# The expert layer of a decoder step: a dense product over all experts in place of a gather of the chosen rows

## The chip, the cores and the metric

The kernel runs on one core of a Trainium2 chip. The metric is device time in microseconds. TensorE (PE in the profile, with its weight loads as PEld) multiplies matrices, VectorE (DVE), ScalarE (ACT) and GpSimd (POOL) work on elements, and SyncE (SP) mostly issues DMAs; each engine runs its own instruction stream, and they meet at semaphores.

## The reference

One layer of a decoder for 1024 prompt tokens and 8 x 8 new tokens, in fp32, width 1024. The front is a combined projection, three branches (a gated local branch, stick-breaking attention over the prompt or over paged caches, attention to a memory), a gated merge and a layer norm. Then comes the expert layer, which the change is about:

```
q = x @ wq                                  # 8 heads, 2 halves of 128
s1, i1 = top_k(q[..., 0, :] . subkeys, 16)  # of 128 keys each
s2, i2 = top_k(q[..., 1, :] . subkeys, 16)
top, sel = top_k(s1[:, None] + s2[None, :], 16)
idx = i1 * 128 + i2 of the 16 selected pairs    # of 16384 experts
g = softmax(top)
hid = u_tab[idx] . x                        # 8 heads x 16 experts per token
y = sum(g * gelu(hid) * v_tab[idx])
x = layer_norm(alpha * x + y)
```

Each expert is one row of 1024 numbers in u_tab and one in v_tab, 64 MB a table.

## The kernel before, in words

Tokens are handled in nine tiles of 128: eight of the prompt, and one with the 64 new tokens (held twice). `GROUPS` (L1897) splits them into groups of 2, 3 and 4 tiles. `build` (L1905) runs the front group by group. `front` (L1929) calls, in this order, `project` (L172), `local_branches` (L297), `attend_prompt` (L503), `attend_sample` (L1042, last group only) and `merge`, which is `gated_sum` (L750), `mix_and_norm` (L866) and `route` (L964). After each, `Gate.close` (L96) makes SyncE, TensorE, ScalarE and VectorE meet. Weights are streamed again for each group. The stages of the front hand their results on through scratch tensors in DRAM; `route` leaves the key scores of each tile in `scores`.

The expert layer is the class `Peer`. GpSimd's stream (`gather`, L1553) runs beside everything else: it loads the scores of a tile, and for each token row and each of the 128 chosen experts it issues one indirect DMA for the row of u_tab and one for that of v_tab (L1566), four choices to a unit, double-buffered. VectorE finds the choices (`TopK`, L1327: rounds of max, index and replace), and for each choice runs one pass over 128x1024 for the dot product (`dot`, L1770) and one to add the weighted row to y (`add`, L1787); ScalarE does the gelu for four choices at a time (L1670). GpSimd may load a new row only when VectorE has used the buffer.

In the order written out by hand, groups 1 and 2 of the front take steps of this as background: `Background` (L139) gives each place in a stage of the front a share of `Peer.vector` and `Peer.scalar` steps for the tiles whose scores exist. Group 0 has no background. What remains after the last group runs in `Peer.rest` (L1861) with nothing beside it. The last tile's 64 tokens are in it twice, each half with half the choices.

## Time and profile before

| | us |
|---|---|
| median of 3 runs | 5381.53 |
| lowest, highest | 5363.47, 5388.33 |
| span of the profiled execution | 5402.9 |
| TensorE busy | 2721.0 |
| VectorE busy | 3707.4 |
| GpSimd busy | 2823.9 |
| ScalarE busy | 1161.2 |
| moved by DMA | 1579.69 MB |

The page gives no time of the profiled execution besides its span, which runs from the first to the last instruction; it is 0.4% over the median. How to read it: the busy times are shares of the whole span, and the stages have different limits, so the views by window and by line come next. In the rows, a duration follows a start time; "x16" counts instructions; what stands in brackets is the engine's idle time before them and what ended it. Matmuls are pipelined and their records overlap at the ends, so rates are taken from counts in a full window or from start to start.

### The profile page before, as it was taken

What the parts mean: (1) busy time and instruction counts of PE and PEld (TensorE: products, weight loads), DVE (VectorE), ACT (ScalarE), POOL (GpSimd) and SP (SyncE); (2) the same over time, 40 slices, a digit from 0 to 9 for tenths busy, and PEclk for the clock granted to TensorE, in tenths of its full rate; (3) what the DMA queues carried; (4) which work ended last, traced back from release to release, by engine and by line L of the source; (5) the groups of instructions that cost most, each with busy time, mean ns of one, the idle gap of its engine ahead of it and who ended that gap; (6) DMA issues with size and microseconds to landing.
All of it is one profiled execution on the core that took longest, in us unless ns stands there. A gap on an engine that the chain in (4) does not pass through costs nothing. (4 is left out here: it accounts for less than half of the span.)

```text
span 5402.9 us, 37933 instructions
## 1 busy us (share of the span) xinstructions
PE 2721.0 (50%) x8368; PEld 1492.2 (28%) x8368; DVE 3707.4 (69%) x6451; ACT 1161.2 (21%) x1815; POOL 2823.9 (52%) x2473
## 2 busy tenths in 40 slices
PE   8578883449877944558888879772000000000000
PEld 6466542335443423432323234331000000000000
DVE  0211487877677978965555568677988788788876
ACT  0330101662110114863333312110000000000000
POOL 0000076545455765433333346565777777777776
PEclk9689995669988965778888889886555555555555
DMA  5244498779889997679888889896888988988887
GB/s 208 83 144 154 170 414 318 246 270 349 329 340 367 393 346 253 200 241 342 323 330 319 304 309 388 329 382 243 295 294 292 332 292 290 325 309 290 309 305 268
DMA packets 468235, 1579.69 MB, mean 292 GB/s; under 512 B 53815, under 2 KB 113259, under 8 KB 451566
## 3 DMA queue, kind: packets, MB, share of 16 engines
q0 software_dynamic: 314960, 1151.48, 59.7%
q1 hardware_dynamic: 122558, 377.48, 18.7%
q10 hardware_dynamic: 30560, 49.03, 2.5%
q8 instruction: 50, 0.82, 0.1%
q14 instruction: 107, 0.88, 0.1%
HBM read 1526.55 MB, written 50.99 MB: 292 GB/s over the span
## 5 line engine op out<-in xcount | busy, mean ns | idle before, releaser
L1566 POOL DMA_INDIRECT peer_urow<-in_peer_u,peer_staged x1088 | 1370.8, 1260 | 1434.3 <-DVE peer_urow L1770 1023.3
L1787 DVE SCALAR_TENSOR_TENSOR peer_y<-peer_vrow,peer_coef,peer_y 128x1024 f32<-128x1024 f32 x1088 | 1396.3, 1283 | 149.6 <-DMA peer_vrow<-in_peer_v,peer_staged 140.8
L1566 POOL DMA_INDIRECT peer_vrow<-in_peer_v,peer_staged x1088 | 1284.6, 1181 | 380.0 <-issue 335.0
L1770 DVE SCALAR_TENSOR_TENSOR peer_urow<-peer_urow,peer_x 128x1024 f32<-128x1024 f32 x1088 | 1327.6, 1220 | 198.4 <-DMA peer_urow<-in_peer_u,peer_staged 157.7
L1670 ACT ACTIVATE peer_coef<-peer_hid 128x4 f32<-128x4 f32 x272 | 55.8, 205 | 2436.1 <-DVE peer_urow L1770 2434.7
L243 PE MATMUL pr_b<-pr_xT,pr_w 128*128 128x256 f32 (+2 forms) x1152 | 387.4, 500 | 94.5 <-DMA pr_xT<-in_xT 72.8
L814 PE MATMUL gs_gp<-gs_xT,gs_w 128*128 128x256 f32 (+2 forms) x1152 | 391.2, 494 | 46.5 <-DMA gs_w<-in_w_gate 46.5
L1561 POOL DMA_DIRECT2D peer_score<-scratch_scores x9 | 5.0, 555 | 663.3 <-SPq L1965 658.0
L243 PEld LDWEIGHTS pr_b<-pr_xT,pr_w 128*128 128x128 f32 x1152 | 225.1, 196 | 255.3 <-issue 170.5
L814 PEld LDWEIGHTS gs_gp<-gs_xT,gs_w 128*128 128x128 f32 x1152 | 223.3, 194 | 202.1 <-issue 141.7
L1213 PE MATMUL sa_z<-sa_kc,sa_qpad 128*64 128x512 f32 x512 | 257.7, 662 | 37.7 <-DMA sa_kc<-in_cache_k 37.7
L824 PE MATMUL gs_bp<-gs_brT,gs_w 128*128 128x256 f32 (+2 forms) x768 | 265.3, 494 | 18.9 <-DMA gs_brT<-scratch_mT 13.9
L1003 PE MATMUL rt_b<-mg_zT,rt_w 128*128 128x256 f32 (+2 forms) x768 | 255.0, 496 | 31.9 <-DMA rt_w<-in_w_q 31.9
L1202 PE MATMUL sa_o<-sa_vc,sa_aT 128*64 128x512 f32 x512 | 228.3, 599 | 15.1 <-ACT sa_aT L1311 15.1
L594 PE MATMUL at_aTp<-at_ident,at_soft 128*128 128x128 f32 x288 | 71.0, 371 | 236.3 <-ACT at_soft L669 236.3
L243 PE MATMUL pr_b<-pr_w,pr_xT 128*128 128x512 f32 x432 | 186.4, 593 | 2.3 <-ACT pr_st L284 2.3
L1003 PEld LDWEIGHTS rt_b<-mg_zT,rt_w 128*128 128x128 f32 x768 | 149.5, 195 | 136.8 <-issue 63.8
L824 PEld LDWEIGHTS gs_bp<-gs_brT,gs_w 128*128 128x128 f32 x768 | 147.4, 193 | 126.2 <-issue 79.8
L922 PE MATMUL mx_mp<-mx_w,mg_zT 128*128 128x512 f32 x288 | 137.2, 639 | 57.4 <-DMA mx_w<-in_w_out 50.3
L1583 POOL COPY peer_staged<-peer_index 128x4 uint32 (+1 forms) x272 | 157.6, 579 | 2.2 <-POOL peer_index L1600 1.0
L434 DVE BATCH_NORM_STATS2 lb_stats<-lb_gv 128x6 f32<-128x512 f32 x9 | 6.2, 685 | 207.8 <-DMA lb_uT<-scratch_uT 207.8
L1776 DVE TENSOR_TENSOR peer_coef<-peer_coef,peer_share 128x4 f32<-128x4 f32 x272 | 43.6, 160 | 151.1 <-ACT peer_coef L1670 80.0
(200 smaller groups left out, 3840.0 us busy)
## 6 DMA issues: line engine op xcount, KB each, us to landing
sa_kc<-in_cache_k SPq DMA_DIRECT2D x128, 512.0 KB, 8.3
sa_vc<-in_cache_v SPq DMA_DIRECT2D x128, 512.0 KB, 7.4
pr_w<-in_w_in SPq DMA_DIRECT2D x27, 2048.0 KB, 10.7
gs_w<-in_w_gate SPq DMA_DIRECT2D x36, 1024.0 KB, 8.2
rt_w<-in_w_q SPq DMA_DIRECT2D x24, 1024.0 KB, 8.0
peer_urow<-in_peer_u,peer_staged POOLq DMA_INDIRECT x1088, 6.1
peer_vrow<-in_peer_v,peer_staged POOLq DMA_INDIRECT x1088, 6.2
gs_w<-in_w_br SPq DMA_DIRECT2D x24, 512.0 KB, 6.6
```

The lines of the kernel that those rows point to most:

```text
L243: last = pe.matmul(out, lhsT(k), rhs(k), start=k == 0, stop=k == KD - 1)
L594: last = pe.transpose(aT_ps[k % 2][:, j:j + P], soft[k % RING][:, j:j + P], ident[:])
L814: last = pe.matmul(gate_ps[j % 2][:, 0:n], wbuf[ug % 3][:, k, mf * P:(mf + 1) * P], xT[:, k, c0:c0 + n], start=k == 0, stop=k == KD - 1)
L824: last = pe.matmul(branch_ps[j % 2][:, 0:n], wbuf[ub % 3][:, k, mf * P:(mf + 1) * P], brT[:, KOFF[b] + k, c0:c0 + n], start=k == 0, stop=k ...
L922: last = pe.matmul(mix_ps[j % 4][:], zT[:, k, n * P:(n + 1) * P], w[:, c, k, :], start=k == 0, stop=k == KD - 1)
L1003: last = pe.matmul(bank[j % 4][:, 0:n], wbuf[u % 3][:, k, b * P:(b + 1) * P], xT[:, k, c0:c0 + n], start=k == 0, stop=k == KD - 1)
L1202: last = pe.matmul(o_ps[:, hf * 512:(hf + 1) * 512], aT[s][:, k * R:(k + 1) * R], vc[s][:, k, hf * 512:(hf + 1) * 512], start=False, stop= ...
L1213: last = pe.matmul(z[s][:], qpad[:, h * R:(h + 1) * R], kc[s][:, :, h * P:(h + 1) * P], start=h == 0, stop=h == HEADS - 1)
L1566: pool.indirect_dma_start(out=rows[b][:], out_offset=None, in_=dr[table], in_offset=bass.IndirectOffsetOnAxis(ap=self.staged[slot][:, k:k ...
L1583: pool.tensor_copy(self.staged[s][:], self.index[:, bass.ds((i * self.BLOCK + s) * ROWS, ROWS)])\
L1770: v.scalar_tensor_tensor(out=self.urow[b][:], in0=self.urow[b][:], scalar=1.0, in1=self.x1[:], op0=ALU.mult, op1=ALU.mult, accum_out=self. ...
L1787: v.scalar_tensor_tensor(out=self.y[:], in0=self.vrow[b][:], scalar=self.coef[:, col:col + 1], in1=self.y[:], op0=ALU.mult, op1=ALU.add).t ...
```

## The change

The tables are no longer gathered. All 16384 experts are computed for all tokens. In a host-side layout, block b of the 128 blocks holds the experts whose second index is b, one per partition by the first index. For a pass of up to three tiles (384, 384 and 320 tokens) and each block, TensorE forms `hid` (experts x tokens, 8 products over the width), ScalarE takes the gelu, VectorE multiplies by the block's weights, and TensorE adds the product with the block of v_tab into y, which stays in six banks of PSUM for the whole pass. Both tables are read once per pass, three times in all.

The weights of a token over the 128 x 128 experts are mostly zero. They come from `Prep`: the selection as before, then the first index, second index and share of each choice are transposed (one item), and for each group of four tokens VectorE compares them with an iota (two operations per token) and TensorE multiplies the two one-hot matrices of each token, which gives that token's 128 x 128 weights (one item per four tokens). ScalarE copies the bank out, and GpSimd's queue stores 32 tokens at a time to the scratch `grown`.

The front runs in two groups, of 3 and 6 tiles. The first has no background. In the second, `project` takes the selection of tiles 0 to 2 and `gated_sum` their one-hot items; all other stages have none. The selection and items of tiles 3 to 8 run in the loop of the experts, at steps written out by hand. `route` also stores the transposed x1 (`x1T`). The rounds of `TopK` are otherwise as they were.

```diff
-        self.peer.scalar(act, self.steps(stage, i, places), self.limit)
+        if stage == "project":
+            self.prep.scalar_pick(act, self.tiles, self.share(self.prep.picks_of(self.tiles), i, places))
+        elif stage == "sum" and i >= 2:
+            self.prep.scalar_spread(act, self.share(len(self.tiles) * ITEMS, i - 2, places - 2))
     def vector(self, v, stage, i, places):
-        self.peer.vector(v, self.steps(stage, i, places), self.limit)
+        if stage == "project":
+            self.prep.vector_pick(v, self.tiles, self.share(self.prep.picks_of(self.tiles), i, places))
+        elif stage == "sum" and i >= 1 and i < places - 1:
+            self.prep.vector_spread(v, self.share(len(self.tiles) * ITEMS, i - 1, places - 2))
+    def tensor(self, pe, stage, i, places):
+        if stage == "sum" and i >= 2:
+            self.prep.tensor_spread(pe, self.share(len(self.tiles) * ITEMS, i - 2, places - 2))
...
+        dr["bank"] = ph.ps("grow", [P, 512])
...
+                bg.tensor(pe, "sum", j + 1, len(jobs) + 1)
...
+                if u == 4:
+                    sp.dma_start(dr["x1T"][:, :, tile0 * P:tile0 * P + T], xT[:]).then_inc(xT_stored, 16)
+            sp.wait_ge(xT_stored, 16)
...
-            pool.indirect_dma_start(
-                out=rows[b][:], out_offset=None, in_=dr[table],
-                in_offset=bass.IndirectOffsetOnAxis(ap=self.staged[slot][:, k:k + 1], axis=0)
-            ).then_inc(loaded[b], 16)
...
+        for _ in range(items):
+            n, r = divmod(self.v_at, ITEMS)
+            if r:
+                g = GROUPS_OF * n + r - 1
+                turned, one, two = self.turned[n % 2], self.first[g % 2], self.second[g % 2]
+                if r == 1:
+                    v.wait_ge(self.emptied, self.item(n, 0) + 1)
+                if g >= 2:
+                    m, q = divmod(g - 2, GROUPS_OF)
+                    v.wait_ge(self.filled, self.item(m, q + 1) + 1)
+                for i in range(GROUP):
+                    t = GROUP * (r - 1) + i
+                    v.tensor_scalar(one[:, i, :], self.iota[:], turned[:, 0, t:t + 1], None, ALU.is_equal)
+                    last = v.tensor_scalar(two[:, i, :], self.iota[:], turned[:, 1, t:t + 1], turned[:, 2, t:t + 1],
+                                           ALU.is_equal, ALU.mult)
+                last.then_inc(self.spread, 1)
+            self.v_at += 1
...
+        for _ in range(items):
+            n, r = divmod(self.pe_at, ITEMS)
+            if self.pe_at:
+                pe.wait_ge(self.emptied, self.pe_at)
+            if r == 0:
+                pe.wait_ge(self.shared, self.SH * n + 4)
+                for i in range(3):
+                    last = pe.transpose(bank[:, i * P:(i + 1) * P], self.picks[n % self.RING][:, i, :], self.ident[:])
+            else:
+                g = GROUPS_OF * n + r - 1
+                pe.wait_ge(self.spread, g + 1)
+                for i in range(GROUP):
+                    last = pe.matmul(bank[:, i * P:(i + 1) * P], self.first[g % 2][:, i, :], self.second[g % 2][:, i, :],
+                                     start=True, stop=True)
+            last.then_inc(self.filled, 1)
+            self.pe_at += 1
...
+        for _ in range(items):
+            n, r = divmod(self.a_at, ITEMS)
+            act.wait_ge(self.filled, self.a_at + 1)
+            if r == 0:
+                if n >= 2:
+                    act.wait_ge(self.spread, GROUPS_OF * (n - 1))
+                act.activation(self.turned[n % 2][:].rearrange("p a t -> p (a t)"), bank[:, 0:3 * P],
+                               ACT.Copy).then_inc(self.emptied, 1)
+            else:
+                g = GROUPS_OF * n + r - 1
+                q, at = divmod(g * GROUP, QUART)
+                if at == 0 and q >= 2:
+                    act.wait_ge(self.g_stored[q % 2], 16 * (q // 2))
+                act.activation(self.stage[q % 2][:, :, at:at + GROUP].rearrange("p j t -> p t j"),
+                               bank[:].rearrange("p (t j) -> p t j", t=GROUP), ACT.Copy).then_inc(self.emptied, 1)
+            self.a_at += 1
...
+            def load_score(n):
+                pool.wait_ge(self.tile_ready, n + 1)
+                if n:
+                    pool.wait_ge(self.picked, self.KSTEP * n)
+                pool.dma_start(self.score[:].rearrange("p a n -> p (a n)"),
+                               self.dr["scores"][n]).then_inc(self.score_loaded, 16)
+            def store(n):
+                for q in range(P // QUART * n, P // QUART * n + quarters[n]):
+                    m, r = divmod(per * q + per - 1, GROUPS_OF)
+                    pool.wait_ge(self.emptied, self.item(m, r + 1) + 1)
+                    pool.dma_start(self.dr["grown"][q], self.stage[q % 2][:]).then_inc(self.g_stored[q % 2], 16)
...
+            for n in range(PASS_TILES):
+                load_score(n)
+            for n in range(PASS_TILES):
+                store(n)
+            load_score(PASS_TILES)
+            for n in range(PASS_TILES, tiles):
+                if n + 1 < tiles:
+                    load_score(n + 1)
+                store(n)
...
+    passes = [list(range(t, min(t + PASS_TILES, tiles))) for t in range(0, tiles, PASS_TILES)]
+    widths = [sum(quarters[n] for n in of) * QUART for of in passes]
...
+    picks_at = [(0, 17), (17, 33), (50, 33), (83, 33), (BLOCKS, 33), (BLOCKS + 33, 33)]
+    spreads_at = [19, 52, 85, BLOCKS + 2, BLOCKS + 35, BLOCKS + 68]
...
+            for p in range(len(passes)):
+                for b in range(PAIRS):
+                    k = PAIRS * p + b
+                    if k >= UB:
+                        sp.wait_ge(dotted, 2 * (k - UB) + 2)
+                    sp.dma_start(u[k % UB][:], dr["expert_u"][b]).then_inc(u_loaded[k % UB], 16)
+                    if k >= UB:
+                        sp.wait_ge(summed, 2 * (k - UB) + 2)
+                    sp.dma_start(w[k % UB][:], dr["expert_v"][b]).then_inc(v_loaded[k % UB], 16)
+                    if b % (CHUNK // 2) == 0:
+                        load_g(p, b // (CHUNK // 2))
+                    if b == PAIRS // 2:
+                        load_x1(p)
+                        if p + 1 < len(passes):
+                            load_xT(p + 1)
...
+            def dot(at):
+                p, j = divmod(at, BLOCKS)
+                k = at // 2
+                if j == 0:
+                    pe.wait_ge(xT_loaded[p % 2], 16 * (p // 2 + 1))
+                if at % 2 == 0:
+                    pe.wait_ge(u_loaded[k % UB], 16 * (k // UB + 1))
+                if at:
+                    pe.wait_ge(gelued, at)
+                for c in range(KD):
+                    last = pe.matmul(hid_ps[:, 0:widths[p]], u[k % UB][:, at % 2, c, :], xT[p % 2][:, c, 0:widths[p]],
+                                     start=c == 0, stop=c == KD - 1)
+                last.then_inc(dotted, 1)
+            def add(at):
+                p, j = divmod(at, BLOCKS)
+                k = at // 2
+                if at % 2 == 0:
+                    pe.wait_ge(v_loaded[k % UB], 16 * (k // UB + 1))
+                if j == 0 and p:
+                    pe.wait_ge(taken, sum(len(of) for of in passes[:p]))
+                pe.wait_ge(weighed, at + 1)
+                t0 = 0
+                for i, n in enumerate(passes[p]):
+                    rows = quarters[n] * QUART
+                    for c in range(2):
+                        last = pe.matmul(y_ps[i][0:rows, c * 512:(c + 1) * 512], coef[at % 2][:, t0:t0 + rows],
+                                         w[k % UB][:, at % 2, c * 512:(c + 1) * 512],
+                                         start=j == 0, stop=j == BLOCKS - 1)
+                    t0 += rows
+                last.then_inc(summed, 1)
+            for at in range(N):
+                dot(at)
+                if at:
+                    add(at - 1)
+                prep.tensor_spread(pe, spreads_in(at))
+            add(N - 1)
...
+            for at in range(N):
+                p, j = divmod(at, BLOCKS)
+                act.wait_ge(dotted, at + 1)
+                if at >= 2:
+                    act.wait_ge(weighed, at - 1)
+                act.activation(hid[at % 2][:, 0:widths[p]], hid_ps[:, 0:widths[p]],
+                               ACT.Gelu_apprx_tanh).then_inc(gelued, 1)
+                prep.scalar_pick(act, range(PASS_TILES, tiles), picks_in(at))
+                prep.scalar_spread(act, spreads_in(at))
+                if p and j in (4, 8, 12):
+                    finish(p - 1, j // 4 - 1)
...
+            def take(p):
+                v.wait_ge(x1_loaded, 16 * (p + 1))
+                v.wait_ge(summed, BLOCKS * (p + 1))
+                for i, n in enumerate(passes[p]):
+                    rows = quarters[n] * QUART
+                    v.scalar_tensor_tensor(out=x1[0:rows, i, :], in0=x1[0:rows, i, :], scalar=ALPHA,
+                                           in1=y_ps[i][0:rows, :], op0=ALU.mult, op1=ALU.add).then_inc(taken, 1)
...
+            for at in range(N):
+                p, j = divmod(at, BLOCKS)
+                m = CHUNKS * p + j // CHUNK
+                nq = widths[p] // QUART
+                if p and j == 1:
+                    take(p - 1)
+                v.wait_ge(gelued, at + 1)
+                if j % CHUNK == 0:
+                    v.wait_ge(g_loaded[m % 2], 16 * (m // 2 + 1))
+                if at >= 2:
+                    v.wait_ge(summed, at - 1)
+                of = grown[m % 2][:, 0:nq, j % CHUNK * QUART:(j % CHUNK + 1) * QUART]
+                v.tensor_tensor(coef[at % 2][:, 0:widths[p]].rearrange("p (q t) -> p q t", q=nq),
+                                hid[at % 2][:, 0:widths[p]].rearrange("p (q t) -> p q t", q=nq),
+                                of, op=ALU.mult).then_inc(weighed, 1)
+                prep.vector_spread(v, spreads_in(at + 1))
+                prep.vector_pick(v, range(PASS_TILES, tiles), picks_in(at))
+                if p and j in (4, 8, 12):
+                    finish(p - 1, j // 4 - 1)
+            take(len(passes) - 1)
+            for i in range(len(passes[-1])):
+                finish(len(passes) - 1, i)
...
+GROUPS = (dict(tiles=3), dict(tiles=6))
...
+        scratch("x1T", P, KD, TPAD)
...
+        scratch("grown", sum(quarters), P, BLOCKS, QUART)
...
+        "expert_u": a["peer_u"][0].reshape(NK, BLOCKS // 2, 2, KD, P).transpose(1, 4, 2, 3, 0),
+        "expert_v": a["peer_v"][0].reshape(NK, BLOCKS // 2, 2, D).transpose(1, 0, 2, 3),
```

## Rows read from the trace of the kernel before

**Rows 1.** the page: span, each engine's busy time, TensorE's tenths by slice:
```profile
span 5402.9 us, 37933 instructions
...
PE 2721.0 (50%) x8368; PEld 1492.2 (28%) x8368; DVE 3707.4 (69%) x6451; ACT 1161.2 (21%) x1815; POOL 2823.9 (52%) x2473
...
PE   8578883449877944558888879772000000000000
```

**Rows 2.** a window: length, busy PE, PEld, DVE, ACT, POOL; clock, DMA, GB/s:
```profile
3690.00:5403.00 1713.00, 0.00 (x0) 0.00 (x0) 1415.34 (x2444) 54.01 (x151) 1307.68 (x1089) 0.50 0.86 300
```

**Rows 3.** groups by line from 3690 us: count, busy, mean ns, idle before:
```profile
L1787 DVE SCALAR_TENSOR_TENSOR peer_y<-peer_vrow,peer_coef,peer_y 128x1024 f32<-128x1024 f32 x484 | 621.3, 1284 | 136.7 <-DMA peer_vrow<-in_peer_v,peer_staged 129.0
```

**Rows 4.** TensorE: one line's group, windows, timeline (start, length in us):
```profile
L922 PE MATMUL mx_mp<-mx_w,mg_zT 128*128 128x512 f32 x288 | 137.2, 639 | 57.4 <-DMA mx_w<-in_w_out 50.3 <-DMA mx_lnb<-in_ln_b 7.0
...
350.00:450.00 100.00, 100.00 (x464) 87.77 (x463) 11.83 (x28) 8.52 (x18) 0.00 (x0) 1.00 0.45 151
...
3200.00:3300.00 100.00, 100.00 (x234) 44.36 (x233) 87.63 (x119) 27.61 (x33) 68.52 (x67) 1.00 0.99 380
...
1307.19 5.32 PE L814 MATMUL gs_gp<-gs_xT,gs_w 128*128 128x384 f32 x16
1312.35 2.75 PE L824 MATMUL gs_bp<-gs_brT,gs_w 128*128 128x384 f32 x8
...
572.96 7.38 PE L1013 MATMUL rt_score<-rt_keysT,rt_queries 128*128 128x128 f32 x64 [0.56 <-ACT rt_queries L1023]
```

**Rows 5.** one VectorE group; timeline of the first selection and last norm:
```profile
L859 DVE TENSOR_TENSOR gs_term<-gs_gate,gs_bp 128x384 f32<-128x384 f32 x16 | 8.9, 553 | 47.6 <-issue 44.3 <-ACT gs_gate L839 3.3
...
586.37 0.53 POOL L1561 DMA_DIRECT2D peer_score<-scratch_scores  x1 [583.18 <-SPq L1965]
...
591.59 0.29 DVE L1356 MAX8 peer_best<-peer_score 128x8 f32<-128x128 f32 x1 [84.87 <-DMA peer_score<-scratch_scores]
...
659.27 0.29 POOL L1600 COPY peer_index<-peer_index_next 128x128 uint32<-128x128 uint32 x1 [72.37 <-DVE peer_index_next L1434]
...
5394.23 0.69 DVE L714 BATCH_NORM_STATS2 peer_stats<-peer_y 128x6 f32<-128x512 f32 x1
...
5399.89 0.34 ACTq L1691 DMA_DIRECT2D out_y<-peer_out  x1
```

**Rows 6.** SyncE's timeline: the DMAs that open group 0's stages and group 1:
```profile
0.86 0.39 SPq L235 DMA_DIRECT2D pr_w<-in_w_in  x1
...
172.84 0.33 SPq L348 DMA_DIRECT2D lb_gv<-scratch_gv  x1
...
231.70 0.35 SPq L556 DMA_DIRECT2D at_neg<-in_neg  x1
...
309.98 0.33 SPq L779 DMA_DIRECT2D gs_bgate<-in_b_gate  x1
...
462.55 0.80 SPq L893 DMA_DIRECT2D mx_w<-in_w_out  x2
...
509.76 1.29 SPq L990 DMA_DIRECT2D rt_w<-in_w_q  x3
...
589.98 0.33 SPq L235 DMA_DIRECT2D pr_w<-in_w_in  x1
```

**Rows 7.** windows of the last group's attention stages; a wait (us, times):
```profile
2099.00:2394.00 295.00, 160.81 (x696) 118.75 (x696) 260.71 (x367) 252.97 (x342) 113.90 (x101) 0.73 0.64 204
2394.00:3118.00 724.00, 609.72 (x1640) 211.54 (x1640) 366.09 (x705) 252.66 (x353) 222.09 (x185) 0.88 0.86 320
...
PE sa_z L1213 <- DMA sa_kc<-in_cache_k: 37.7, 8, 6.5
```

**Rows 8.** TensorE's timeline in sample attention, idle before in brackets:
```profile
2624.58 7.03 PE L1213 MATMUL sa_z<-sa_kc,sa_qpad 128*64 128x512 f32 x16
...
2642.39 8.72 PE L1213 MATMUL sa_z<-sa_kc,sa_qpad 128*64 128x512 f32 x16 [2.84 <-DMA sa_kc<-in_cache_k]
...
2651.98 7.08 PE L1202 MATMUL sa_o<-sa_vc,sa_aT 128*64 128x512 f32 x16 [0.47 <-ACT sa_aT L1311]
```

More of the change, by code:

```diff
@@ new lines, in rounds, with __init__ @@
+    def rounds(self):
+        for h in range(PH):
+            yield from self.keys(h)
+        yield from self.sums()
+        for h in range(0, PH, 2):
+            yield from self.pairs(h)
+        for p in range(2):
+            yield from self.lookup(p)
+        assert self.n == self.peer.KSTEP
+        yield from self.shares()
+GROUPS_OF = P // GROUP
+ITEMS = 1 + GROUPS_OF
+class Prep:
+    KSTEP = 5 * PH + 1 + 5 * PH // 2 + 5 + 3
+    SH = 4
+    STEPS = KSTEP + 5
+    RING = 3
+    def __init__(self, sem, dr, ph):
+        self.dr = dr
+        self.iota = ph.sb("iota", [P, P])
+        self.ident = ph.sb("ident", [P, P])
@@ new lines, in tensor_spread @@
+    def tensor_spread(self, pe, items):
+        bank = self.dr["bank"]
+        for _ in range(items):
[14 more added lines that the diff above has]
+            self.pe_at += 1
@@ L1617, in _, with stores @@
+    def stores(self, block, quarters):
+        per = QUART // GROUP
+        tiles = len(quarters)
         @block.gpsimd
         def _(pool):
[L1619 to L1631 removed]
@@ L1878, in _ @@
+            for i in range(len(passes[-1])):
+                finish(len(passes) - 1, i)
+            act.wait_ge(y_stored, 16 * tiles)
         @block.vector
         def _(v):
-            n0 = -(-self.v_at // per_tile)
-            self.vector(v, per_tile, n0 * per_tile)
-            with v.Fori(n0, last) as n:
-                for j in range(UNITS):
-                    for k in range(ROWS):
-                        self.vector_step(v, n, j, k, True, EARLY_PARTS)
-            rows, second = self.HALVES[1]
@@ L1887, in _ @@
-            v.wait_ge(self.picked, self.KSTEP * self.n_tiles)
-            v.tensor_copy(self.index_next[rows, 0:self.TKN // 2], self.index_next[rows, second]).then_inc(self.halved, 1)
-            for j in range(self.units_of(last)):
-                for k in range(ROWS):
-                    self.vector_step(v, last, j, k, True, None)
-            self.vector_close(v)
-GROUPS = (
-    dict(tiles=2, shares=None),
-    dict(tiles=3, shares=dict(project=69, local=27, prompt=42, sum=56, mix=18, route=31)),
-    dict(tiles=4, shares=dict(project=83, local=32, prompt=44, sample=82, sum=82, mix=25, route=48)),
-)
+            dve.open(v)
```

547 lines of the change are left out of this document (183 added, 364 removed).

## Prediction

> **What bounds the kernel now.** I read the page first: TensorE works for only half of the span [rows 1]. The table by stretches shows why [rows 2]. Up to about 3690 us the layer's front (projection, branches, attention, merge, routing) runs, with the expert layer's gathers and VectorE rows as background. After that comes a tail of 1713 us in which TensorE executes nothing; VectorE is busy for 1415 us of it and GpSimd for 1308. The table by line names VectorE's work there [rows 3]: passes over 128x1024 rows, two per expert choice, 1.28 us each for the adding one, each fed by an indirect DMA from GpSimd. So the gather loop sets the end, paced by VectorE with GpSimd close behind, and TensorE is free. The change uses this free engine. The question is whether the dense product is short enough.
>
> **Price of a TensorE product.** This decides the case. The trace shows two records for each fp32 product: line 922 issues 2 x 8 products for each of 9 tiles, 144 in all, and has 288 records [rows 4]. With 512 moving columns, a window that is busy throughout at the full 2.4 GHz holds 234 records in 100 us, 427.4 ns each; with 256 columns 464, 215.5 ns each [rows 4]. With 384 columns, 16 records run from 1307.19 to 1312.35 us, 322.5 ns each [rows 4]. For 320 columns I take the middle of 215.5 and 322.5: 269 ns. Weight loads lie beside the products (PEld busy 44 of the 100 us at 512 columns). For 128 columns, 64 records take 7.38 us, 115 ns each [rows 4].
>
> **The experts, added.** There are 3 passes of 128 blocks, 384 steps. A step has 8 products over the pass's tokens (384, 384 and 320 columns) and 6 products of 512 columns. Passes 1 and 2: 16 x 322.5 + 12 x 427.4 ns = 5.16 + 5.13 = 10.29 us a step. Pass 3: 16 x 269 ns + 5.13 us = 9.44 us. Sum: 128 x (10.29 + 10.29 + 9.44) = 3843 us.
>
> One-hot products for six tiles run in the same loop: 5 x 32 + 16 = 176 items of 4 products (8 records), 0.92 us each, and 6 sets of transposes of 0.7 us. That is 166 us on TensorE itself, so it counts in full.
>
> What lies beside it: VectorE weighs a block with one 128x384 product, 0.55 us [rows 5]; its eight one-hot operations have a third of those columns, so 0.55 each is their upper bound; some 2.2 selection rounds take about 1 us each, since a whole selection of 69 rounds ran from 591.6 to 659.3 us [rows 5]. At most 7.2 us of a step of 11.2. Gelu and weighing of a block run under the 5.13 us of the block before, so I cost them at nothing; without that cover each step would gain about 1.5 us. ScalarE has a gelu and one copy of the bank, under 1 us each. Transfers: 1 MB of tables and 0.19 MB of weights per step, about 115 GB/s, where the window at 3200 us moved 380 GB/s beside a full TensorE [rows 4]. Nothing.
>
> One place is not covered: GpSimd's queue. It loads the scores of tile n + 1 behind the last store of tile n - 1's weights, which waits for the one-hot item of step 51. VectorE's selection of tile 5 starts at step 50 and waits for those scores, and the weighing of block 51 is queued behind it. By the steps above that store starts about 18 us after block 50's first product ends. A score load of 5.2 us (586.4 to 591.6, [rows 5]), up to 8 us more behind a 2 MB store, and 2.5 us of rounds and weighing make 26 to 34, where TensorE wants the block at 22.4. Late by 4 to 12 us, and tiles 6 and 8 (steps 83 and 161) repeat it. With the slow clock behind each pause: 30 us (10 to 50).
>
> Start: 15 us, as the gated sum's fixed part below. End: three reads of PSUM of some 1.2 us, then three norms in series of 5.7 us (5394.23 to 5399.89, [rows 5]) with a square root's wait and a store: 30 us. Experts: 3843 + 166 + 30 + 15 + 30 = 4084 us.
>
> **The front, without background and in two groups.** Group 0 of before ran without background, so its stages give prices [rows 6]: project 172, local 59, prompt attention 78, gated sum 153, mix 47, route 80 us for two tiles. Each TensorE stage keeps its fixed part (the stage less its records) and takes the new columns.
> - Project: a third tile costs 384 x (322.5 - 215.5) + 48 x 427.4 ns = 62 us, so 234. Six tiles: 370 + 18 = 388. Three selections of 68 us on VectorE hide under this.
> - Local: about 25 us a tile and 9 fixed, 84 and 158 (up to 25 more).
> - Prompt attention is ScalarE's: 253 of the 295 us of the last group's stage, for 48 pieces [rows 7], 5.3 us a piece with the background's gelus in it. Group 0's stage had 4.9 a piece. 24 pieces: 120. 72 pieces: 380 (353 at 4.9, 442 at 295 / 48).
> - Sample attention: 724 us, TensorE busy for 610 [rows 7]. It waited 38 us for pages [rows 7], and the gathers that ran beside are gone. I take 685, bounds 610 and 724.
> - Gated sum: 640 records, 138 us of the 153, so 15 fixed; 640 x 322.5 ns + 15 = 221. Six tiles: 640 x (427.4 + 215.5) ns + 15 = 426. The one-hot items of tiles 0 to 2 come on top, 96 x 0.92 + 2 = 90 us, and some 52 of them share a place with another and wait for ScalarE to empty the bank. The nearest row has TensorE idle 0.47 us for a copy of 256 columns [rows 8]; at 512 about 0.7, so 36 us (0 to 75). Together 552.
> - Mix: 63 and 109. Route: 111 and 204; the new store of x1T is issued at its fifth weight unit and lies beside the products.
>
> Group 0: 234 + 84 + 120 + 221 + 63 + 111 = 833. Group 1: 388 + 158 + 380 + 685 + 552 + 109 + 204 = 2476. The front then takes 3309 us against 3690, a gain of 381. The tail of 1713 goes, and 4084 come.
>
> **Sum.** 5403 - 381 - 1713 + 4084 = 7393 us of span. The median of the runs is 5381.5, 0.4% under the profiled span of 5402.9; so 7364, told as 7370.
>
> **A rule against the rows.** The rows give two records of 427 ns for each 512-column product [rows 4]. The Trainium skill (Perfetto Trace Analysis, Engine Utilization) rates TensorE at 307.2 G outputs a second and halves that for the form FP32_LOW_HIGH, which would be 427 ns for a whole product. By that rule the experts would be some 2000 us shorter; the trace disagrees.
>
> **The rivals.**
> *Half price, not slower.* If the two records of a product ran at the price of one in the expert loop, experts and one-hot items would cost half of 4009: 7370 - 1997 = 5373, as before. Its place is the pair of records; it decides below a step of (5403 - 3309 - 241) / 384 = 4.8 us. For it: nothing in the rows. Against it: every full window. The page's rule above would make this case. 2%.
>
> *The handover becomes the bound.* In a step with a one-hot item, TensorE's item, ScalarE's copy, VectorE's eight operations and the selection follow each other. If VectorE took 14 us there instead of 7.2, the 176 steps would stretch by 3 us, and a pausing TensorE slows: after 2.84 us of waiting, 16 records of 512 columns took 8.72 us, where 16 others took 7.03 [rows 8]. 176 x (3 + 1.7) = 830, about 8200 us. For it: the rounds of a selection wait for each other. Against it: VectorE's upper bound fills two thirds of a step. 8%.
>
> *A lower clock.* TensorE's tenths show a 9 only in single slices of 135 us [rows 1], so a load as long as the expert loop is not shown; in the full windows the granted clock was 1.00 [rows 4]. If a tenth of the expert loop ran at 1.2 GHz, 400 us more: 7770. 5%.
>
> *A shorter front.* Sample attention at 610, prompt attention at 353, and the gated sum 36 less: 7230; below 7210 5%.
>
> **How the numbers follow.** The forecast, a TensorE that runs without pauses at its full clock, has 80%: 7370. The low end is 7210, by the front's bounds. High end: sample 40, attention 60, local 50, gated sum 40, GpSimd's queue 20, edges of the passes 50, together 260: 7630. The range leaves out the handover, the clock, the half price and a still shorter front, 20%. Differences under 0.5% can't be told from none here. Only the half price could end below or beside the time of before: faster 1%, same 1%, slower 98%.
>
> **What would show it.** Right: a loop of 384 steps of 10.3 us with TensorE over 97% busy and clock 1.00; two records per product; the front's end near 3310 us; three pauses of about 10 us near steps 52, 85 and 163. Pauses at every step with an item would show the handover; slices at clock 0.5, the clock. If products of 512 columns started 427 ns apart, the prediction falls altogether.

## The result, and the profile after

| | before | after |
|---|---|---|
| median, us | 5379.99 | 7448.9 |
| lowest, highest | 5363.47, 5388.33 | 7442.21, 7453.07 |
| span of the profiled execution | 5402.9 | 7447.3 |

The ratio is 1.3845 (95% interval 1.3805 to 1.3884): the kernel after is slower by 38%. The forecast was 7370 with a range of 7210 to 7630.

The page of the kernel after: span, busy times, and TensorE's tenths with its granted clock by slices of 186 us.

```profile
span 7447.3 us, 56003 instructions
...
PE 6806.9 (91%) x21323; PEld 3709.6 (50%) x21323; DVE 1835.4 (25%) x5470; ACT 1370.5 (18%) x2042; POOL 24.3 (0%) x49
...
PE   9688897567988888889999999999999999999998
...
PEclk9689998778998999899999999999999999999999
```

TensorE, busy for half of the span before [rows 1], is now busy for 91%, and in the expert loop, the last 22 slices, it has nothing but nines up to the last. GpSimd's 2824 us and half of VectorE's 3707 are gone. The loop as one window, and TensorE's waits in it (us in total, times, the longest):

```profile
3320.00:7447.00 4127.00, 4062.41 (x12178) 2160.58 (x12178) 907.39 (x3121) 405.83 (x606) 14.32 (x27) 0.99 0.37 131
...
PE ex_y L1798 <- DVE ex_coef L1868: 31.4, 3, 12.5
PE ex_hidp L1782 <- DMA ex_u<-in_expert_u: 23.8, 1, 23.8
PE ex_hidp L1782 <- ACT ex_hid L1828: 0.6, 1, 0.6
```

4062 of 4127 us are products at a clock of 0.99, with transfers at 131 GB/s. This stands where the tail of 1713 us without TensorE stood [rows 2]. SyncE's timeline gives the stages of the front; these rows open the second group's projection, local branch, prompt attention, sample attention, gated sum and mix, and the experts:

```profile
829.29 0.33 SPq L249 DMA_DIRECT2D pr_w<-in_w_in  x1
...
1222.96 0.33 SPq L362 DMA_DIRECT2D lb_gv<-scratch_gv  x1
...
1369.79 0.35 SPq L570 DMA_DIRECT2D at_neg<-in_neg  x1
...
1729.87 0.25 SPq L1132 DMA_DIRECT2D sa_table<-in_table  x1
...
2391.62 0.35 SPq L794 DMA_DIRECT2D gs_bgate<-in_b_gate  x1
...
2998.30 0.81 SPq L909 DMA_DIRECT2D mx_w<-in_w_out  x2
...
3315.85 0.33 SPq L1724 DMA_DIRECT2D ex_lng<-in_ln_g  x1
```

TensorE's timeline in the loop: a step of pass 2, and one of pass 3.

```profile
5824.13 5.33 PE L1782 MATMUL ex_hidp<-ex_xT,ex_u 128*128 128x384 f32 x16
5829.29 5.31 PE L1798 MATMUL ex_y<-ex_v,ex_coef 128*128 128x512 f32 x12
5834.44 5.32 PE L1782 MATMUL ex_hidp<-ex_xT,ex_u 128*128 128x384 f32 x16
...
6301.09 4.58 PE L1782 MATMUL ex_hidp<-ex_xT,ex_u 128*128 128x320 f32 x16
6305.50 5.46 PE L1798 MATMUL ex_y<-ex_v,ex_coef 128*128 128x512 f32 x12
6310.89 4.57 PE L1782 MATMUL ex_hidp<-ex_xT,ex_u 128*128 128x320 f32 x16
```

From start to start, pass 2's step takes 10.31 us (forecast 10.29). Pass 3's takes 9.80 where 9.44 was forecast.

### The profile page after: what moved, and what is told of

It reads as the page before. It is cut to its first block, busy times and chain, and to the rows that moved or that the text cites. A ratio compares the mean times of both kernels' runs of the same rounds, so it can differ in the third digit from the quotient of the medians.

```text
span 7447.3 us, 56003 instructions
## 1 busy us (share of the span) xinstructions
PE 6806.9 (91%) x21323; PEld 3709.6 (50%) x21323; DVE 1835.4 (25%) x5470; ACT 1370.5 (18%) x2042; POOL 24.3 (0%) x49
## 4 chain that ended last, share of the span: by engine, by line
PE 82%; ACT 7%; issue 5%; DMA 3%; SPq 1%; DVE 1%; ACTq 0%; POOL 0%; DVEq 0%; POOLq 0%
PE ex_y L1798 25%; PE ex_hidp L1782 24%; PE pr_b L257 8%; PE gs_gp L829 5%; PE rt_b L1023 3%; PE gs_bp L839 3%; PE sa_z L1233 3%; PE sa_o L1222 2%; PE ex_grow L1598 2%; ACT L683 2%; PE mx_mp L938 2%; PE gs_grow L1598 1%; ACT prep_stage L1619 1%; ACT at_soft L683 1%; ACT at_soft L678 1%
## 5 line engine op out<-in xcount | busy, mean ns | idle before, releaser
L1798 PE MATMUL ex_y<-ex_v,ex_coef 128*128 128x512 f32 (+1 forms) x4608 | 2066.0, 596 | 31.4 <-DVE ex_coef L1868 31.4
L1782 PE MATMUL ex_hidp<-ex_xT,ex_u 128*128 128x384 f32 (+1 forms) x6144 | 1950.5, 471 | 24.4 <-DMA ex_u<-in_expert_u 23.8
L1782 PEld LDWEIGHTS ex_hidp<-ex_xT,ex_u 128*128 128x128 f32 x6144 | 1146.0, 191 | 778.2 <-issue 163.1
L1798 PEld LDWEIGHTS ex_y<-ex_v,ex_coef 128*128 128x128 f32 (+1 forms) x4608 | 841.6, 185 | 1091.5 <-issue 996.1
L1868 DVE TENSOR_TENSOR ex_coef<-ex_hid,ex_g 128x384 f32<-128x384 f32 (+1 forms) x384 | 205.8, 536 | 3270.4 <-ACT ex_hid L1828 3270.4
L829 PE MATMUL gs_gp<-gs_xT,gs_w 128*128 128x384 f32 (+2 forms) x1152 | 390.0, 492 | 31.8 <-DMA gs_w<-in_w_gate 31.8
L257 PE MATMUL pr_b<-pr_xT,pr_w 128*128 128x384 f32 (+2 forms) x1152 | 377.0, 491 | 39.7 <-DMA pr_xT<-in_xT 39.7
L1578 DVE TENSOR_SCALAR prep_second<-prep_iota,prep_turned 128x128 f32<-128x128 f32 x1088 | 370.4, 340 | 0.0
L1577 DVE TENSOR_SCALAR prep_first<-prep_iota,prep_turned 128x128 f32<-128x128 f32 x1088 | 304.8, 280 | 101.8 <-ACT prep_turned L1612 52.8
L839 PE MATMUL gs_bp<-gs_brT,gs_w 128*128 128x512 f32 (+2 forms) x768 | 262.9, 491 | 8.4 <-DMA gs_brT<-scratch_mT 8.4
```

Source lines behind the costliest of these rows:

```text
L257: last = pe.matmul(out, lhsT(k), rhs(k), start=k == 0, stop=k == KD - 1)
L829: last = pe.matmul(gate_ps[j % 2][:, 0:n], wbuf[ug % 3][:, k, mf * P:(mf + 1) * P], xT[:, k, c0:c0 + n], start=k == 0, stop=k == KD - 1)
L839: last = pe.matmul(branch_ps[j % 2][:, 0:n], wbuf[ub % 3][:, k, mf * P:(mf + 1) * P], brT[:, KOFF[b] + k, c0:c0 + n], start=k == 0, stop=k ...
L1577: v.tensor_scalar(one[:, i, :], self.iota[:], turned[:, 0, t:t + 1], None, ALU.is_equal)
L1578: last = v.tensor_scalar(two[:, i, :], self.iota[:], turned[:, 1, t:t + 1], turned[:, 2, t:t + 1], ALU.is_equal, ALU.mult)
L1782: last = pe.matmul(hid_ps[:, 0:widths[p]], u[k % UB][:, at % 2, c, :], xT[p % 2][:, c, 0:widths[p]], start=c == 0, stop=c == KD - 1)
```

## The experiments

The theory: the expert loop is TensorE's records and nothing else, two for each fp32 product. The rivals are the handover between the engines, the transfers, and the one-hot items' chain. Times are compared with the kernel after, 7448.9 us, unless another is named, and are medians of four to six runs; "one run" marks the others.

### Half of the width products (half_dot)

```diff
-                for c in range(KD):
+                for c in range(KD // 2):
...
-                                     start=c == 0, stop=c == KD - 1)
+                                     start=c == 0, stop=c == KD // 2 - 1)
```

> Only the first four of the eight width products of hid are formed (half of the dot product is left out); transfers, gelu, weighing and one-hot items stay. If the expert loop is set by TensorE's records alone: eight records less a step, 8 x 322.5 ns = 2.58 us in passes 1 and 2 (step 10.31 to 7.73) and 8 x 269 ns = 2.15 us in pass 3 (9.80 to 7.65); 256 x 2.58 + 128 x 2.15 = 936 us, so about 6513 us. If the handover between the engines (gelu, weighing, items) or the tables' transfers set the loop's pace, which stay as they are: less than half of that, 7000 us or more, with TensorE waiting in every step.

Measured: 6528.2 us (one run), 921 less, where 936 was expected. TensorE's timeline of a step with an item, and its waits for the weighing in the loop:

```profile
4299.94 2.75 PE L1782 MATMUL ex_hidp<-ex_xT,ex_u 128*128 128x384 f32 x8
4302.52 5.31 PE L1798 MATMUL ex_y<-ex_v,ex_coef 128*128 128x512 f32 x12
4307.67 1.05 PE L1598 MATMUL ex_grow<-prep_second,prep_first 128*128 128x128 f32 x8
4308.56 2.75 PE L1782 MATMUL ex_hidp<-ex_xT,ex_u 128*128 128x384 f32 x8
...
PE ex_y L1798 <- DVE ex_coef L1868: 39.8, 3, 15.7
```

The step with an item falls from 11.21 to 8.62 us, by the 2.58 us of the records taken out, and even so TensorE doesn't wait on the handover in any ordinary step. Only the three pauses grow, by 8 us. The pace is set by TensorE's records; neither the handover nor the transfers set it, even with a quarter of a step's work gone.

### No selections and items in the loop (no_items)

```diff
     def picks_in(at):
-        total = 0
+        return 0
...
     def spreads_in(at):
-        total = 0
+        return 0
...
-                q0, nq = passes[p][0] * (P // QUART), widths[p] // QUART
+                q0, nq = 0, widths[p] // QUART
...
-                prep.stores(block, quarters)
+                prep.stores(block, quarters[0:PASS_TILES])
```

> The expert loop without the selections and one-hot items of tiles 3 to 8; passes 2 and 3 use the weights of tiles 0 to 2 (what is left out: the weights of tiles 3 to 8). If the items cost TensorE's own 166 us and the three pauses on the scores 31 us with about 7 us of slower clock behind them: 204 us less, 7245 us, and no wait for the weighing in the loop. If the chain of item, copy, VectorE and selection costs more than TensorE's own records: more than 260 us less, below 7190. If the items hide beside other work: under 60 us less.

Measured: 7242.0 us (one run), 207 less where 204 was expected. No wait for the weighing is left in the loop. The items cost TensorE's own time and the three pauses; the chain behind them costs nothing more.

### Scores loaded ahead (score_early)

```diff
-            def store(n):
+            def store(n, early=None):
                 for q in range(P // QUART * n, P // QUART * n + quarters[n]):
+                    if early and q == P // QUART * n + quarters[n] - 1:
+                        load_score(early)
...
             load_score(PASS_TILES)
+            load_score(PASS_TILES + 1)
             for n in range(PASS_TILES, tiles):
-                if n + 1 < tiles:
-                    load_score(n + 1)
-                store(n)
+                store(n, n + 2 if n + 2 < tiles else None)
```

> GpSimd's queue loads the scores of tile n + 2 ahead of the last quarter's store of tile n's weights instead of behind it. If the three pauses (31.4 us in all, near steps 52, 85 and 163) come from that order in the queue, they go, with the slow clock behind each: 38 us less, 7411 us, and no wait for the weighing in the loop. If the selection itself is late (VectorE's queue), the three waits stay at 7 to 12 us each and the time at 7449.

Measured: 7410.8 us, 38 less, as expected. All of TensorE's waits in the loop:

```profile
PE ex_hidp L1783 <- DMA ex_u<-in_expert_u: 23.2, 1, 23.2
PE ex_hidp L1783 <- ACT ex_hid L1829: 0.6, 1, 0.6
```

The three pauses came from the order in GpSimd's queue.

### The last tile's product 128 wide (wide_last)

```diff
                     rows = quarters[n] * QUART
...
-                        last = pe.matmul(y_ps[i][0:rows, c * 512:(c + 1) * 512], coef[at % 2][:, t0:t0 + rows],
+                        last = pe.matmul(y_ps[i][:, c * 512:(c + 1) * 512], coef[at % 2][:, t0 + rows - P:t0 + rows],
...
-                act.dma_start(dr["y"][n][0:rows, :], x1[0:rows, i, :]).then_inc(y_stored, 16)
+                act.dma_start(dr["y"][n][0:rows, :], x1[P - rows:P, i, :]).then_inc(y_stored, 16)
...
```

What asked for this experiment was the weight loads (PEld) of pass 3 in the kernel after; in brackets is the load unit's idle time before each:

```profile
6308.08 0.19 PEld L1798 LDWEIGHTS ex_y<-ex_v,ex_coef 128*128 128x128 f32 x1 [0.24 <-issue]
6309.03 0.19 PEld L1798 LDWEIGHTS ex_y<-ex_v,ex_coef 128*64 128x64 f32 x2 [0.76 <-issue]
6309.51 0.14 PEld L1798 LDWEIGHTS ex_y<-ex_v,ex_coef 128*64 128x64 f32 x1 [0.29 <-issue]
...
6310.89 1.11 PEld L1782 LDWEIGHTS ex_hidp<-ex_xT,ex_u 128*128 128x128 f32 x5 [0.81 <-issue]
```

Loads of one width follow each other with 0.24 us idle, beside the product that runs. Where the stationary tile goes from 128 columns to 64, and back, the idle time is 0.76 and 0.81: the load comes about 0.5 us later than its place in the row of even width, and so no longer beside the product before it.

> In pass 3 the last tile's product into y takes 128 stationary columns in place of 64 (the 64 tokens of the tile and the 64 before them; the first half of the result is not used), so all weight loads of the loop are 128 wide; records and columns stay. If the change of the stationary width makes the loads late (0.24 us at 128 to 64 and 0.10 us back, per step): pass 3's step goes from 9.80 to 9.46 us, 128 x 0.34 = 44 us less, 7405 us. If 320 moving columns cost more than I took, or the pass's transfers do: the step stays at 9.80 and the time at 7449.

Measured: 7403.7 us, 45 less. The step of pass 3, from TensorE's timeline:

```profile
6300.00 4.47 PE L1782 MATMUL ex_hidp<-ex_xT,ex_u 128*128 128x320 f32 x16
6304.31 5.31 PE L1798 MATMUL ex_y<-ex_v,ex_coef 128*128 128x512 f32 x12
6309.46 4.47 PE L1782 MATMUL ex_hidp<-ex_xT,ex_u 128*128 128x320 f32 x16
```

It is 9.46 us, within 0.02 of the forecast of 9.44, and 320 columns cost 269 ns a record, as guessed. Twice the stationary columns cost nothing; the change of width had cost 0.34 us a step.

### The copy of the one-hot bank, in the other order (copy_order) and in a row (copy_flat)

```diff
-                act.activation(self.stage[q % 2][:, :, at:at + GROUP].rearrange("p j t -> p t j"),
-                               bank[:].rearrange("p (t j) -> p t j", t=GROUP), ACT.Copy).then_inc(self.emptied, 1)
+                act.activation(self.stage[q % 2][:, :, at:at + GROUP],
+                               bank[:].rearrange("p (t j) -> p j t", t=GROUP), ACT.Copy).then_inc(self.emptied, 1)
```

> ScalarE's copy of the one-hot bank goes through the same elements in the other order: the four tokens innermost, so that it writes runs of 16 bytes and reads with a stride of 512, where it wrote single elements 128 bytes apart and read in a row. If the scattered write makes the copy 1.055 us: between 0.58 and 0.8 us, and the 49 waits of the second group's gated sum (55.6 us) shrink by up to 0.47 us each: up to 23 us less, 7426. If the price is of any strided side: 1.0 us or more and no gain.

The copy in a row:

```diff
-                act.activation(self.stage[q % 2][:, :, at:at + GROUP].rearrange("p j t -> p t j"),
-                               bank[:].rearrange("p (t j) -> p t j", t=GROUP), ACT.Copy).then_inc(self.emptied, 1)
+                act.activation(self.stage[q % 2][:].rearrange("p j t -> p (j t)")[:, P * at:P * (at + GROUP)],
+                               bank[:], ACT.Copy).then_inc(self.emptied, 1)
```

> ScalarE's copy of the one-hot bank writes in a row as it reads (the weights then stand in the wrong order in the scratch; that is what is left out). If the scattered write is the cost: the copy takes 0.58 us in place of 1.055, the 49 waits for it in the second group's gated sum shrink by 0.47 us each, 23 us less, about 7426, and the expert loop, where the copy hides, keeps its steps of 11.21 us. If 512 columns cost that much in any order: 1.05 us and 7449.

The copies (count, busy, mean ns) and TensorE's waits for them in the second group's gated sum, first after, then with the other order:

```profile
L1619 ACT ACTIVATE prep_stage<-gs_grow 128x512 f32<-128x512 f32 x96 | 101.4, 1057 | 241.6 <-PE gs_grow L1598 241.6
...
PE gs_grow L1598 <- ACT prep_stage L1619: 55.6, 49, 1.1
```

```profile
L1619 ACT ACTIVATE prep_stage<-gs_grow 128x512 f32<-128x512 f32 x96 | 57.3, 597 | 239.7 <-PE gs_grow L1598 239.7
...
PE gs_grow L1598 <- ACT prep_stage L1619: 33.6, 49, 0.7
```

Measured: 7424.3 us with the other order and 7425.0 in a row (one run), 25 and 24 less, and 597 ns for the copy in both. So the scattered write was the whole of the 460 ns between them: a run of 16 bytes is as good as one row, and the stride of 512 bytes on the reading side costs nothing. The Trainium skill (SBUF — State Buffer, the note on cachelines under "Door 1: The DMA port swizzle") says that SBUF works in lines of 16 bytes and that each access that crosses to a new one pays; the trace agrees, 1057 against 597 ns. It also says there that non-contiguous PSUM patterns slow matmuls; for ScalarE's read the two orders show no difference.

### The front in three groups (three_groups, three_groups_copy)

```diff
-GROUPS = (dict(tiles=3), dict(tiles=6))
+GROUPS = (dict(tiles=2), dict(tiles=3), dict(tiles=4))
...
-                    bg = NoBackground() if g == 0 else Background(prep, range(starts[g]))
+                    bg = Background(prep, range(PASS_TILES)) if g == len(GROUPS) - 1 else NoBackground()
```

> The front in three groups of 2, 3 and 4 tiles as in the kernel before, the expert layer dense as in the kernel after; selection and one-hot items of tiles 0 to 2 run in the last group's projection and gated sum. Products cost the same per column at 256, 384 and 512 columns (0.842, 0.840 and 0.835 ns per record), so if only the fixed parts of the stages come a third time (project about 45 us, local 10, attention 5, gated sum 15, mix 14, route 17): about 106 us more, 7555 (60 to 140 more), all of it ahead of the experts. If the streaming of the weights for a third time were what the grouping is about (a stage bound by transfers): more than 200 more. If the grouping is worth nothing: 7449.

Measured: 7631.3 us, 182 more, a miss: 106 was expected, 140 at most. By the stages' starts, project, local, attention, mix and route cost 14 to 18 us more each, 83 together; that is the fixed parts' share, near the 91 forecast for these stages, though not in its proportions (project 16 in place of 45, attention 17 in place of 5). The gated sums cost 97 more in place of 15. A window of the last group's gated sum, and TensorE in it:

```profile
2720.00:3270.00 550.00, 447.98 (x1417) 264.39 (x1417) 207.05 (x808) 118.95 (x124) 5.99 (x11) 0.82 0.24 92
...
2918.78 1.05 PE L1598 MATMUL gs_grow<-prep_second,prep_first 128*128 128x128 f32 x8
2920.97 1.16 PE L1598 MATMUL gs_grow<-prep_second,prep_first 128*128 128x128 f32 x8 [1.14 <-ACT prep_stage L1619]
2923.27 2.08 PE L1598 MATMUL gs_grow<-prep_second,prep_first 128*128 128x128 f32 x8 [1.14 <-ACT prep_stage L1619]
```

With four tiles the stage has half the places, so four or five items follow each other (a set of transposes counts as one), each but the first after a wait for the copy. After two such waits the same eight records take 2.08 us in place of 1.05: the clock has gone to its lower level, 1.2 GHz, and the mean over the stage is 0.82. The next run tests that reading, with the copy in the other order.

> The front in three groups, with the copy of the bank in the other order (0.60 us in place of 1.055). In three_groups the last group's gated sum took 551 us at a granted clock of 0.82: the items of tiles 0 to 2 share 23 places there, and TensorE waits 72 times for the copy (81.6 us); its records were busy for 448 us where 640 x 427.4 ns + 90 us of items are 364 at the full clock. If only the waits count: 72 x 0.46 = 33 us less, 7598. If the waits are also what takes the clock down, and shorter ones let it recover, up to 84 us more: between 7514 and 7598, with a clock over 0.9 in that stage. If the clock is low there for another reason: 0.82 again and 7598 or more.

Measured: 7538.2 us, 93 less than with the slow copy. The same stage, which now ends at 3179.8:

```profile
2720.00:3190.00 470.00, 390.06 (x1417) 218.78 (x1417) 202.47 (x808) 77.84 (x125) 6.91 (x13) 0.96 0.30 115
...
PE gs_grow L1598 <- ACT prep_stage L1619: 49.4, 72, 0.7
...
2915.94 1.16 PE L1598 MATMUL gs_grow<-prep_second,prep_first 128*128 128x128 f32 x8 [0.69 <-ACT prep_stage L1619]
2917.79 1.16 PE L1598 MATMUL gs_grow<-prep_second,prep_first 128*128 128x128 f32 x8 [0.69 <-ACT prep_stage L1619]
```

The waits fell by 32 us (81.6 to 49.4); another 58 us came back as TensorE's busy time (448 to 390) at a clock of 0.96. So of what the shorter waits gave back, nearly two thirds came by way of the clock. In the kernel after, where mostly two items share a place and three share a few, the clock of that stage was 0.97.

### The three repairs together (all_fp32)

> The three small repairs together on the kernel after, in fp32: the last tile's product 128 wide, the scores loaded ahead, the copy of the bank in the other order. Alone they gave 45, 38 and 25 us. If they are independent (pass 3, three pauses, gated sum): 108 us less, 7341. If the pauses and the copy share a cause, as the copy feeds the stores that the scores waited behind: 7350 to 7380. A time under 7250 would mean that something other than TensorE's records was still in the way.

Measured: 7344.3 us, 105 less than after; ratio to before 1.3661 (1.3614 to 1.3708). The three gave 108 us one by one, so they are independent within 3 us, and together they are worth 1.4%. What TensorE still waits in the loop is 23.6 us at its start.

### One record for a product (one_record)

The operands of the loop's two products are made float32r on the chip; everything else stays fp32. So the loop computes with converted operands; how much precision that costs is not shown here.

```diff
+LOW = mybir.dt.float32r
...
-        coef = [ph.sb(f"coef{i}", [P, WIDE]) for i in range(2)]
+        coef = [ph.sb(f"coef{i}", [P, WIDE], LOW) for i in range(2)]
+        ur = [ph.sb(f"ur{i}", [P, KD, P], LOW) for i in range(2)]
+        wr = [ph.sb(f"vr{i}", [P, D], LOW) for i in range(WR)]
+        xTr = ph.sb("xTr", [P, KD, WIDE], LOW)
...
+                act.activation(ur[at % 2][:], u[k % UB][:, at % 2, :, :], ACT.Copy).then_inc(u_cast, 1)
...
+                v.tensor_copy(wr[at % WR][:], w[k % UB][:, at % 2, :]).then_inc(v_cast, 1)
...
```

> The products of the expert loop take operands of the type float32r (ScalarE rounds the block of u_tab and x, VectorE the block of v_tab and the weighed hid, on the chip); the one-hot products and the front stay fp32. It asks what a product costs if it isn't two fp32 records. Theory, the price hangs on the record and a product is now one: 256 steps of 5.16 and 128 of about 4.8 us, 1935 us, with the items 166 and the rest 80, experts about 2180, total about 5500. If such a record is also cheaper by half, TensorE needs 2.6 us a step and something else is the bound: 541 MB at the 380 GB/s of the busiest window are 1424 us, and VectorE and ScalarE have 2 to 3 us a step without items and about 6 with one; 208 x 3.1 + 176 x 6 = 1700 us, total about 5050. If the loop is not set by TensorE's records: no less than 7000.

Measured: 4932.1 us; ratio to before 0.9174 (0.9145 to 0.9204), faster by 8%. That is under both expected times: 5500 for one record at the old price, and about 5050 for a cheaper one. TensorE in pass 3, and the loop's two groups of products (count, busy, mean ns, idle before):

```profile
4700.77 1.54 PE L1802 MATMUL ex_y<-ex_vr,ex_coef 128*128 128x512 f32 x6
4702.15 1.34 PE L1787 MATMUL ex_hidp<-ex_xTr,ex_ur 128*128 128x320 f32 x8
4703.32 1.54 PE L1802 MATMUL ex_y<-ex_vr,ex_coef 128*128 128x512 f32 x6
...
L1802 PE MATMUL ex_y<-ex_vr,ex_coef 128*128 128x512 f32 (+1 forms) x2304 | 626.8, 409 | 132.4 <-DVE ex_coef L1899 120.6 <-issue 11.5
L1787 PE MATMUL ex_hidp<-ex_xTr,ex_ur 128*128 128x384 f32 (+1 forms) x3072 | 614.4, 344 | 104.5 <-ACT ex_hid L1845 73.6 <-ACT ex_xTr L1835 30.9
```

Half the records (2304 and 3072 for 4608 and 6144), and each is cheaper too: six of 512 columns from 4700.77 to 4702.15 are 230 ns each, against 427. A product costs 230 in place of 2 x 427 = 854 ns, 3.7 times less, and a step of pass 3 takes 2.55 us. The Trainium skill (FP8 and Floating Point Precision, TensorE Precision Notes) says that true FP32 takes four passes through the array; by that, as an estimate, an fp32 product would take four times 230, 920 ns. The trace, with 854 in two records, about agrees.

### What bounds the loop then (one_record_no_items, all_one_record)

> The kernel with float32r operands without the selections and one-hot items of tiles 3 to 8; passes 2 and 3 use the weights of tiles 0 to 2 (what is left out: the weights of tiles 3 to 8). It asks what bounds the loop once a product is one record. If VectorE's and ScalarE's work in the steps with items does, those steps fall to what TensorE or the transfers need: TensorE 8 x 184 + 6 x 230 ns = 2.85 us in passes 1 and 2 and 2.55 in pass 3, transfers 1.19 MB at 410 GB/s = 2.9 us; 384 x 2.95 + 60 = 1193 us behind a front of 3316, about 4510. If the transfers were the bound in all passes already, or the handover of hid from engine to engine is: 4700 or more.

Measured: 4580.3 us (one run), 352 less than with the items; 4510 was expected. A window of one_record in pass 1, among steps with items; then, without items, a window across the end of pass 1, and the waits in the loop:

```profile
3500.00:3700.00 200.00, 156.97 (x847) 133.33 (x846) 174.35 (x631) 100.54 (x119) 3.18 (x6) 0.94 0.81 309
```

```profile
3600.00:3800.00 200.00, 168.68 (x788) 148.01 (x786) 85.43 (x140) 91.55 (x122) 0.00 (x0) 0.93 0.96 378
...
PE ex_hidp L1788 <- ACT ex_hid L1846: 100.8, 42, 9.1
PE ex_hidp L1788 <- ACT ex_xTr L1836: 30.7, 3, 27.5
```

With items VectorE is the busiest engine, 174 of 200 us, ahead of TensorE with 157 and ScalarE with 101; so it is VectorE's work that sets most of the pace of those steps. Not all of the 352 us is that: the items' own products on TensorE are about 160 of them, an estimate from the fp32 loop (176 times 11.21 less 10.31 us). Without items the transfers stand close to TensorE: the DMA engines are 96% busy at 378 GB/s, where the fp32 loop took 131. ScalarE appears as the last releaser since it also rounds the table's block, which it can do only when that has come: in this window it waited 23.0 us for blocks of u_tab. How the remaining 70 us divide between transfers and TensorE was not tried.

> The same three repairs on the kernel with float32r operands (4932 us). The front's part stays: 25 us less. In the loop VectorE waited 53 us for scores, and TensorE 111 us for the weighing, the longest 17.7 at a time; if the scores are behind these, 45 us less as well, total about 4860. The width of the last tile gives nothing where the transfers take the step (410 GB/s in pass 3), up to 40 us where TensorE does (its step there is 2.55 us): down to 4820. If VectorE's own work in the steps with items sets the pace, the early scores give nothing: 4907.

Measured: 4848.1 us; ratio to before 0.9022 (0.8998 to 0.9045). This is the fastest kernel of the study, 9.8% under before. 84 us came from the repairs, of 72 expected. TensorE's waits for the weighing fell from 120.6 to 76.8 us, and VectorE's wait for scores from 53.0 to 1.8 us; what the last tile's width gave among the 84 was not tried apart.

## Why the prediction was right, point by point

The forecast lay 79 us under the result. Its parts, by span: the front 3316 where 3309 was forecast, +7; the experts 4131 where 4084 was, +47; then the 0.4% from span to median, which the kernel before showed and the kernel after doesn't (7447.3 and 7448.9): it took 29 us off the sum, and telling 7364 as 7370 put 6 back.

**The price of a product** [rows 4] was right and carried everything: two records, 322.5 and 427.4 ns, a step of 10.29 us against 10.31. The half price did not come: 6144 and 4608 records in the loop, two for each product, at their full price.

**The cover of gelu and weighing** held with room: even with 2.58 us less work on TensorE no ordinary step waited (half_dot). The handover rival falls with that, and the clock of 0.99 over 4127 us rules out the lower clock.

**Pass 3** was mis-sized: 9.44 forecast, 9.80 measured, 46 us over 128 steps. The records had the forecast price; the change of the stationary width was missing, and wide_last gave it back. The rest of the experts' +47 is small errors that cancel: the pauses +8 and the steps of passes 1 and 2 +5, the items and the end of the loop -6 each.

**The three pauses** came out as forecast: 31.4 us in three, the first up to 3905 us near step 52, and with the slower clock behind each 38 us (score_early) where 30 was taken.

**The front** was right in sum by luck, since two errors cancel. Group 0 took 829 us (833 forecast). In group 1, the gated sum took 607 us, not 552. The nearest row, a wait of 0.47 us for a copy of 256 columns [rows 8], was scaled to 0.7 us for 512, but this copy writes scattered and held TensorE 1.1 us, 49 times: 55.6 us of waits against 36. A further 6 us were a wait for the branches' transfers and 5 one for VectorE. The other 24 stand in no wait but, nearly all, in busy time: TensorE was busy for 524 us where the forecast's records and items make 502. The stage as a window, and a place with three items in it:

```profile
2393.00:2998.00 605.00, 523.70 (x2057) 340.00 (x2057) 222.58 (x848) 131.97 (x148) 5.88 (x11) 0.97 0.23 89
...
2656.17 1.05 PE L1598 MATMUL gs_grow<-prep_second,prep_first 128*128 128x128 f32 x8
2658.35 1.16 PE L1598 MATMUL gs_grow<-prep_second,prep_first 128*128 128x128 f32 x8 [1.13 <-ACT prep_stage L1619]
2660.65 2.08 PE L1598 MATMUL gs_grow<-prep_second,prep_first 128*128 128x128 f32 x8 [1.14 <-ACT prep_stage L1619]
```

The third item's records took 2.08 us, as in three_groups: the lower clock after repeated waits, which the forecast of this stage had left out.

Against that, sample attention took 662 us in place of 685, prompt attention 360 in place of 380 and local 147 in place of 158. In sample attention TensorE waited for pages 2 us where it had waited 38 [rows 7], which is what I took off, and was also busy for 587 us in place of 610. Prompt attention took 5.0 us a piece, near group 0's 4.9 without background and not the 5.3 taken. Local has no such price: three_groups shows 59, 82 and 103 us for 2, 3 and 4 tiles, 22 a tile, where 25 was taken. That the missing background is what made the two attention stages shorter fits, but no run tries it alone.

**The rival on the other side**, half price for a product, gave 5373 as the point beside before. Its condition, a step below 4.8 us, was the right place to look: with float32r the loop took 4932 - 3316 = 1616 us, 4.2 us a step with the items in it, and the time is below that of before.

## What to carry to other kernels

Before replacing a gather with a dense product, price the product per record and count its records, from rows of the same type and width; here 14 fp32 products a block for 128 experts of which a token uses one in 128 cost 4131 us, where the tail of 1713 us went and the front became 374 us shorter. The type of the operands decided the sign: the same plan with float32r operands made it faster by 8%, at a cost in precision that isn't measured here. A short wait that comes again and again before TensorE should be priced with the clock, not by its own length alone.

## What the runs showed of the hardware

- A change of the stationary width from 128 to 64 columns and back made the weight load miss its place beside the running product (0.76 and 0.81 us idle before it in place of 0.24): 0.34 us for the pair of changes; 64 columns saved nothing over 128.
- A float32r product of 512 columns took 230 ns, one record, against 854 for fp32, two records of 427.
- ScalarE's 128x512 copy out of PSUM took 1057 ns with 4-byte writes 128 bytes apart and 597 ns with 16-byte runs or in a row, whatever the reading order.
- In three_groups, waits of 1.14 us, several in a row between one-hot items of about 1 us, went with a granted clock of 0.82 over the stage, and the items behind the second wait took 2.08 us in place of 1.05; with waits of 0.69 us at the same places the clock was 0.96 (three_groups_copy).
